# Differential attention in a hybrid block: five score banks per map, with one run of keys given to either query tile by weights

## The diff under test

A map takes five score banks instead of six. Keys lie in four runs of four tiles, and run 0 is scored for tile a, runs 0, 1 and 2 for tile b. The fourth run is a spare: on cores 0 to 3 it holds tile b's last four tiles, on cores 4 to 7 the second four tiles of tile a. The queries for it are a weighted sum of both tiles' queries with weights 0 and 1 that the host gives per core. Its maxima and sums go to tile a or tile b by an added strike of -1e30 and a 0/1 weight, and its value product has columns of its own in PSUM and is added to tile a or b with the same weights. A head now has five score units, eight exponentials, four combines and five groups of turns, and both tiles of a head are read, squared, normed, turned and split together. The turned outputs use the bank of the turns. The reciprocal of the row sum moves from the read of the output to the square and the norm. The order of the work on every engine in attention is written anew, with chunks of the output projection at other places. In the projections, the loads of x for group 1 stand ahead of the rope table, ScalarE copies two value tiles earlier among the splits of x, and the first scores stand at other places among the last value products.

```diff
-UNITS_PER_HEAD = 6
-GROUPS_PER_HEAD = 6
-ITEMS = 2 * DH
+RUNS = 4
+SPARE = 3
+UNITS_PER_HEAD = 5
+EXPS_PER_HEAD = 8
+GROUPS_PER_HEAD = 5
+PIECES_PER_HEAD = 4
+OF_B, OF_A, OF_SPARE = 0, 1, 2
+RUN_A, RUN_2, RUN_3, RUN_01 = range(4)
+CHOICES = 3 * RUNS
...
+def unit_runs(u):
+    if u == 2:
+        return [(0, 0, 0), (1, 0, 0)]
+    m = u // 3
+    return [(m, 0, 1), (m, 1, 1)] if u in (0, 3) else [(m, 2, 1), (m, SPARE, 2)]
+EXPS = [(0, 0, 2, 0, RUN_01, OF_B), (1, 0, 1, 0, RUN_2, OF_B), (1, 1, 1, 0, RUN_3, OF_SPARE), (2, 0, 1, 0, RUN_A, OF_A),
+        (2, 1, 1, 1, RUN_A, OF_A), (3, 0, 2, 1, RUN_01, OF_B), (4, 0, 1, 1, RUN_2, OF_B), (4, 1, 1, 1, RUN_3, OF_SPARE)]
+def exps_through(n):
+    h, u = divmod(n, UNITS_PER_HEAD)
+    return EXPS_PER_HEAD * h + max(i for i, e in enumerate(EXPS) if e[0] == u) + 1
+GROUP_FIRST = (0, 4, 8, 12, 0)
+GROUP_PIECE = (0, 1, 1, 2, 3)
+def out_units_beside(h, g):
+    if h < DH - 2:
+        return [2 * h, 2 * h + 1] if g == GROUPS_PER_HEAD - 1 else []
+    if h == DH - 2:
+        return [EARLY + 2 * (g - 3), EARLY + 2 * (g - 3) + 1] if g >= 3 else []
+    return [EARLY + 4 + 2 * g, EARLY + 5 + 2 * g] if g < 4 else []
...
-    PAIRS = (2, 0, 4)
+    PAIRS = (4, 2, 0)
...
-    def score_bank(unit):
-        return PAIRS[unit % 3]
-    def probs_of(item):
-        return (probs_b if slot_of(item) == 1 else probs_a)[item // 2 % 2]
+    def score_bank(n):
+        return PAIRS[(n + 1) % 3]
...
                 if g == 0:
+                    for c in range(KC):
+                        load_x(1, c)
+                        if c in (2, 4):
+                            load_xn(7 + (c - 2) // 2)
                     load_rope_k(1)
-                    for c in range(2):
-                        load_x(1, c)
-                    load_xn(7)
-                    load_xn(8)
-                    for c in range(2, KC):
-                        load_x(1, c)
                 else:
...
+            def o_scale(h):
+                pool.wait_ge(o_squared, 2 * h + 2)
+                both = slice(2 * h, 2 * h + 2)
+                step(pool.tensor_scalar(o_rstd[:, both], o_ss[:, both], 1.0 / VD, EPS, ALU.mult, ALU.add))
+                step(pool.tensor_tensor(o_rstd[:, both], o_rstd[:, both], half[:, :].broadcast_to([P, 2]), ALU.pow))
+                if h >= 1:
+                    pool.wait_ge(o_turned, h)
+                for s in range(2):
+                    pool.tensor_scalar(o_norm[:, s, :], o_row[:, s, :], o_rstd[:, 2 * h + s:2 * h + s + 1], o_scale_col(h, s),
+                                       ALU.mult, ALU.mult).then_inc(o_normed, 1)
...
+            for h in range(DH):
+                for u in out_units_beside(h, GROUPS_PER_HEAD - 1) if h < DH - 2 else []:
+                    lo_early(u)
+                o_scale(h)
...
+            def exp(h, i):
+                u, first, banks, m, col, of = EXPS[i]
+                act.wait_ge(bias_ready, 2 * h + m + 1)
+                if h >= 2 and i == 0:
+                    act.wait_ge(turned, GROUPS_PER_HEAD * (h - 1))
+                b = score_bank(UNITS_PER_HEAD * h + u) + first
+                if u == 2:
+                    to = probs_a[h % 2][:, m, :]
+                else:
+                    run = 2 * (u % 3) + first
+                    to = probs_b[h % 2][:, m, run * HT:(run + banks) * HT]
+                act.activation(to.rearrange("p (a n) -> p a n", a=banks), ps[:, b:b + banks, :], ACT.Exp,
+                               bias=of_map(bias, h, m, 3)[:, of:of + 1],
+                               accum_out=of_map(sums, h, m, RUNS)[:, col:col + 1]).then_inc(exped, 1)
...
+            def o_square(h, s):
+                act.wait_ge(o_read, 2 * h + s + 1)
+                if h >= 1 or s >= 1:
+                    act.wait_ge(o_squared, 2 * h + s)
+                act.activation(o_junk[:, :], o_row[:, s, :], ACT.Square, scale=o_scale_col(h, s),
+                               accum_out=o_ss[:, 2 * h + s:2 * h + s + 1]).then_inc(o_squared, 1)
+            def o_hi(h):
+                act.wait_ge(o_turned, h + 1)
+                act.activation(mix_hi[:, :, 4 + h, :], ps[:, TURN_BANK, 0:2 * P].rearrange("p (s n) -> p s n", s=2), ACT.Copy)\
...
-                for c in range(KC - 2):
+                for c in range(KC):
                     hi_x(g + 1, c)
-                    if g == 0 and c in (2, 4):
-                        square(7 + (c - 2) // 2)
-                copy_v(PER_GROUP * g + 2)
-                copy_v(PER_GROUP * g + 3)
-                hi_x(g + 1, KC - 2)
-                hi_x(g + 1, KC - 1)
+                    if c == 4:
+                        copy_v(PER_GROUP * g + 2)
+                        copy_v(PER_GROUP * g + 3)
+                    if g == 0 and c >= KC - 2:
...
+            for i in range(4):
+                exp(0, i)
             copy_v(TILES - 2)
             copy_v(TILES - 1)
+            for i in range(4, EXPS_PER_HEAD):
+                exp(0, i)
+            for h in range(DH):
+                more = h + 1 < DH
+                for g in range(GROUPS_PER_HEAD):
+                    copy_a(GROUPS_PER_HEAD * h + g)
+                    if g == 0 and h >= 1:
+                        o_square(h - 1, 0)
+                        o_square(h - 1, 1)
+                    for i in ((0,), (1, 2), (3,), (4, 5), (6, 7))[g] if more else ():
+                        exp(h + 1, i)
+                    if g == 2 and h >= 1:
+                        o_hi(h - 1)
+                    for u in out_units_beside(h, g):
                         hi_tail(u)
+            o_square(DH - 1, 0)
+            o_square(DH - 1, 1)
...
+            def spare_queries():
+                dve.wait_ge(q_copied, 4)
+                dve.wait_ge(swa_turned, 2 * GROUP)
+                dve.tensor_scalar(qs_spare[:, :, :], qs[:, 0, :, :], spare_of_a, None, ALU.mult).then_inc(q_spare_made, 1)
+                dve.wait_ge(q_spare_made, 1)
+                dve.scalar_tensor_tensor(qs_spare[:, :, :], qs[:, 1, :, :], spare_of_b, qs_spare[:, :, :], ALU.mult, ALU.add)\
+                    .then_inc(q_spare_made, 1)
+            def top_of(h, u):
+                n = UNITS_PER_HEAD * h + u
+                b = score_bank(n)
+                dve.wait_ge(scored, n + 1)
+                if u in (0, 3):
+                    to = of_map(tops, h, u // 3, RUNS)[:, RUN_01:RUN_01 + 1]
+                    dve.tensor_reduce(to, ps[:, b:b + 2, :], AX.XY, ALU.max).then_inc(topped, 1)
+                elif u in (1, 4):
+                    to = of_map(tops, h, u // 3, RUNS)[:, RUN_2:RUN_3 + 1]
+                    dve.tensor_reduce(to, ps[:, b:b + 2, :], AX.X, ALU.max).then_inc(topped, 1)
+                else:
+                    to = tops[:, 2 * h * RUNS:2 * (h + 1) * RUNS].rearrange("p (m a) -> p m a", m=2)[:, :, RUN_A]
+                    dve.tensor_reduce(to, ps[:, b:b + 2, :], AX.X, ALU.max).then_inc(topped, 1)
+            def bias_of(h, m):
+                dve.wait_ge(topped, UNITS_PER_HEAD * h + (3, 5)[m])
+                of = choice[:, 0:CHOICES].rearrange("p (a n) -> p a n", a=3)
+                sum_wait(dve.tensor_tensor(of, of_map(tops, h, m, RUNS).unsqueeze(1).broadcast_to([P, 3, RUNS]),
+                                           strike.rearrange("p (a n) -> p a n", a=3), ALU.add))
+                dve.tensor_reduce(of_map(bias, h, m, 3), of, AX.X, ALU.max, negate=True).then_inc(bias_ready, 1)
...
+            def factor_of(h):
+                dve.wait_ge(exped, EXPS_PER_HEAD * (h + 1))
+                dve.wait_ge(bias_ready, 2 * (h + 1))
+                of = choice[:, :].rearrange("p (m a n) -> p m a n", m=2, a=3)
+                for m in range(2):
+                    last = dve.tensor_tensor(of[:, m], of_map(sums, h, m, RUNS).unsqueeze(1).broadcast_to([P, 3, RUNS]),
+                                             weights.rearrange("p (a n) -> p a n", a=3), ALU.mult)
+                sum_wait(last)
+                sum_wait(dve.tensor_reduce(totals[:, :].rearrange("p (m a) -> p m a", m=2), of, AX.X, ALU.add))
+                inverse = recip[:, 2 * h * 3:2 * (h + 1) * 3]
+                sum_wait(dve.reciprocal(inverse, totals[:, :]))
+                sum_wait(dve.scalar_tensor_tensor(factor[:, 3 * h:3 * h + 3], inverse[:, 3:6], neg_lam[:, 0:1], totals[:, 0:3],
+                                                  ALU.mult, ALU.mult))
+            def combine(h, piece):
+                of = 3 * h + (OF_B, OF_B, OF_SPARE, OF_A)[piece]
+                dve.scalar_tensor_tensor(piece_of(h, piece, 0), piece_of(h, piece, 1), factor[:, of:of + 1], piece_of(h, piece, 0),
                                          ALU.mult, ALU.add).then_inc(combined, 1)
+            def o_read_of(h):
+                dve.wait_ge(attended, GROUPS_PER_HEAD * (h + 1))
+                if h >= 1:
+                    dve.wait_ge(o_normed, 2 * h)
+                own = [ps[:, O_BANK, n * VD:(n + 1) * VD] for n in range(3)]
+                for s in range(2):
```

(224 more changed lines are left out.)

255 lines of the change are left out of this document (41 added, 214 removed).

## The program it belongs to

```python
def diff_attention(q, k, v, lam, subln_g, lambda_init):
    ...
    key_chunk = jnp.arange(s) // CHUNK
    def block(args):
        qi, idx = args
        q_chunk = (idx * Q_BLOCK + jnp.arange(Q_BLOCK)) // CHUNK
        sc = jnp.einsum('bhqd,bhkd->bhqk', qi, kt).astype(jnp.float32) * (HEAD_DIM ** -0.5)
        mask = key_chunk[None, :] <= q_chunk[:, None]
        sc = jnp.where(mask[None, None], sc, NEG)
        p = jax.nn.softmax(sc, axis=-1).reshape(b, h, 2, Q_BLOCK, s)
        a = p[:, :, 0] - lam * p[:, :, 1]
        return jnp.einsum('bhqk,bhkv->bhqv', a.astype(vt.dtype), vt)
    o = lax.map(block, (qb, jnp.arange(nqb)))
    o = o.transpose(1, 0, 3, 2, 4).reshape(b, s, h, DIFF_V_DIM)
    o = rms_norm(o, subln_g) * (1.0 - lambda_init)
    return o.reshape(b, s, h * DIFF_V_DIM)

def reference(x, w_in, ...):
    ...
    mixed = jnp.concatenate([out_a, out_b], axis=-1) @ w_out[l]
    x = x + rms_norm(mixed, norm_mix_post[l])
    h = rms_norm(x, norm_ffn_pre[l])
    f = (jax.nn.silu(h @ w_gate[l]) * (h @ w_up[l])) @ w_down[l]
    x = x + rms_norm(f, norm_ffn_post[l])
```

## Baseline

| what | value |
|---|---|
| time, median of 3 runs | 527.55 us (526.57 to 528.07) |
| profiled execution, its own time | 525.57 us |
| its span on the slowest core | 523.9 us |
| TensorE busy | 506.0 us, 97% of the span |
| VectorE / ScalarE busy | 291.2 / 290.8 us, 56% each |
| 250 to 300 us: TensorE / VectorE / ScalarE busy | 49.89 / 37.90 / 34.86 us |
| mean granted TensorE clock in that stretch | 1.00 |
| TensorE's waits in all: high part of x; values; probs_b; low part of x; ring | 7.2; 1.8; 1.4; 1.2; 0.2 us |
| one exponential of 1024 columns / read of its sum | 1114 / about 200 ns |
| short steps on the way to the factor | 148 to 507 ns each |

### Its profile

The page is one execution under the profiler, slowest core; times in us unless marked ns, Lnnn a source line. Parts: engine busy times, 40 slices in busy tenths (PEclk is TensorE's granted clock), DMA queues, the critical chain, the costliest instruction groups (busy, mean ns, idle before and its releaser), DMA issues.

```text
span 523.9 us, 8420 instructions; the slowest of 8 cores (520.8 to 523.9 us)
## 1 busy us (share of the span) xinstructions
PE 506.0 (97%) x2543; PEld 407.5 (78%) x2543; DVE 291.2 (56%) x473; ACT 290.8 (56%) x533; POOL 71.8 (14%) x114
## 2 busy tenths in 40 slices
PE   4999999899999999998999999999999999999995
PEld 3898877787887778765777788878888888888884
DVE  3817891655604560424697777845657554468514
ACT  4745542972765385474667666855926537056411
POOL 1012250733005000300033212100000000000001
PEclk9999999999999999999999999999999999999998
DMA  7965949422702240102700302659566676656602
GB/s 216 315 219 137 276 143 230 133 80 63 215 5 102 61 121 20 43 19 71 251 2 1 122 2 83 201 145 300 182 191 187 183 188 184 193 179 194 191 18 81
DMA packets 37157, 72.61 MB, mean 139 GB/s; under 512 B 4213, under 2 KB 6005, under 8 KB 37114
## 3 DMA queue, kind: packets, MB, share of 16 engines
q1 hardware_dynamic: 37114, 72.07, 46.3%
HBM read 71.01 MB, written 1.05 MB: 138 GB/s over the span
## 4 chain that ended last, share of the span: by engine, by line
PE 87%; DMA 5%; DVE 2%; issue 2%; ACT 2%; SPq 1%; DVEq 0%; POOLq 0%; ACTq 0%; POOL 0%
PE ps L1349 22%; PE ps L1351 22%; PE ps L1350 22%; PE ps L1514 5%; PE ps L1540 4%; DMA xt_raw<-xt 3%; PE ps L1524 2%; DMA xn_sb<-xn 2%; PE ps L1359 2%; PE ps L1362 2%; PE ps L1365 2%; PE ps L1509 1%; PE ps L1611 1%; PE ps L1472 1%; PE ps L1496 1%
## 5 line engine op out<-in xcount | busy, mean ns | idle before, releaser
L1148 DVE SCALAR_TENSOR_TENSOR ring_lo<-ring_raw,columns,ring_hi 128x512 fp32r<-128x512 f32 x96 | 66.3, 750 | 16.0 <-ACT ring_hi L771 16.0
L1349 PE MATMUL ps<-ring_hi,h_hi 128*128 128x512 f32 x176 | 69.0, 392 | 0.0
L771 ACT ACTIVATE ring_hi<-ring_raw,columns 128x512 fp32r<-128x512 f32 x96 | 62.3, 722 | 11.5 <-DMA ring_raw<-w_gu 11.3
L1351 PE MATMUL ps<-ring_hi,h_lo 128*128 128x512 f32 x176 | 68.6, 390 | 0.0
L1350 PE MATMUL ps<-ring_lo,h_hi 128*128 128x512 f32 x176 | 68.5, 389 | 0.0
L1349 PE MATMUL ps<-wkv_hi,xt_hi 128*128 128x512 f32 x128 | 51.1, 399 | 0.0
L1351 PE MATMUL ps<-wkv_hi,xt_lo 128*128 128x512 f32 x128 | 49.9, 390 | 0.0
L1350 PE MATMUL ps<-wkv_lo,xt_hi 128*128 128x512 f32 x128 | 49.9, 390 | 0.0
L692 ACT ACTIVATE keys<-turns 32x512 f32<-32x512 f32 x64 | 40.2, 628 | 8.2 <-POOL turns L570 7.3
L1349 PE MATMUL ps<-xt_hi,wkv_hi 128*128 128x512 f32 x96 | 39.6, 412 | 1.2 <-DVE xt_lo L960 1.2
L1349 PEld LDWEIGHTS ps<-ring_hi,h_hi 128*128 128x128 f32 x176 | 33.0, 188 | 7.2 <-issue 0.4
(11 more groups left out here) (184 smaller groups left out, 979.2 us busy)
## 6 DMA issues: line engine op xcount, KB each, us to landing
ring_raw<-w_gu SPq DMA_DIRECT2D x88, 256.0 KB, 3.8
ring_raw<-w_down SPq DMA_DIRECT2D x44, 256.0 KB, 3.3
xn_sb<-xn SPq DMA_DIRECT2D x17, 512.0 KB, 6.2
xt_raw<-xt SPq DMA_DIRECT2D x32, 256.0 KB, 4.4
ring_raw<-w_out SPq DMA_DIRECT2D x12, 256.0 KB, 7.2
wkv_raw<-w_kd SPq DMA_DIRECT2D x8, 256.0 KB, 7.0
own_raw<-w_dq SPq DMA_DIRECT2D x8, 256.0 KB, 7.6
own_raw<-w_qa SPq DMA_DIRECT2D x8, 256.0 KB, 3.3
```

Source lines behind the costliest of these rows:

```text
L771: act.activation(hi, raw, ACT.Copy, scale=gain).then_inc(tail_hi_done, 1)
L1148: dve.scalar_tensor_tensor(lo, raw, gain, hi.bitcast(F32), ALU.mult, ALU.subtract).then_inc(tail_split, 1)
L1349: pe.matmul(to, a_hi, b_hi, start=first, stop=False)
L1351: return pe.matmul(to, a_lo, b_hi, start=False, stop=last)
```

## Measured

The edit cost 5.3% of the run time.

The changed kernel takes 554.8 us (554.25 to 555.23) where the kernel before takes 527.1 us beside it: 27.75 us more, a ratio of 1.0528 with a 95% interval of 1.0500 to 1.0555. The forecast was slower, 534 us, with a range up to 542. The direction held; the size was missed by 21 us.

What follows compares the result with a forecast made beforehand. TensorE was taken to bind in attention, with the new order making it and VectorE take turns: 20 us of waits and 1 in the tail, against 12 saved and 1 to 2 returned, given as +6 to +7; 534 us expected, between 523 and 542.

Steps and rivals of the forecast that it cites:

- Less work for TensorE, 12 us: Attention: one score unit, mask pair, turn and value group fewer per head, 3.0 us each, 12 us over four heads.
- The waits of heads 1 and 2: Attention: TensorE idles near 5.5 us for the read, 1 for squares, 2 for the split; 8 to 9 us per head.
- The first head: Start of attention: the prediction gave no wait for this head, only for heads 1, 2 and the last.
- The last head and the tail: End of attention: about 3 us of waits in the last head, perhaps 1 us before the turn of normed rows.
- The clock: TensorE in attention: the prediction had no term for a lower granted clock.
- The projections: Projections ahead of attention: the new orders may return 1 to 2 us of waits.
- 20 + 1 less 12 less 1 to 2: Whole kernel: 20 us given back in attention, 1 in the tail, 12 saved, 1 to 2 returned; given as +6 to +7.

## Looking back

### Why the forecast had the direction and missed the size

**The main cause.** In attention the change makes TensorE and VectorE wait for each other. A head needs three score units before its first bias; VectorE then takes maxima, factor, four combines and another bias in one queue, and the read of the last head's output, on which TensorE's first value group waits, stands behind them. In one head of the changed kernel TensorE waits 8.75 us in a cycle of 26.3 us, where a head took 17.6 us before. Order and amount both count. The same instructions in a better order (the read moved ahead of the third maximum, the split of the turned output ahead of the fifth, TensorE's score units and turns and ScalarE's squares moved to match) took 541.0 us instead of 554.8, maxima over a quarter of the columns 543.2, both together 534.6. VectorE's 52% of the span hides how little slack it has: in a head it keeps 13.5 us of work (13.6 before), while TensorE's falls from 17.4 to 14.3.

"PSUM — Partial Sum Buffer" in the Trainium skill, section "Engine vs sequencer instructions", states that ScalarE's and VectorE's queues are strict FIFO. This trace agrees: the first value group of head 1 waited 3.19 us for a read that was last in a row of 11.5 us, and in the better order, where the read stands earlier, those waits fell from 6.4 to 1.0 us.

**Less work for TensorE, 12 us: right, and swallowed.** The forecast took 3.0 us off each head. The stages of the changed kernel add up with that saving, 14.3 us of TensorE work in a head instead of 17.4. In the kernel with the better order and the shorter maxima, at a clock of 1.00, a cycle less its waits is 14.7 us.

**The waits of heads 1 and 2: right in all, one term too high.** The forecast laid out VectorE's queue from the first score unit to the read (11 us; 11.7 in the trace), with 5.5 us of waits up to the first value group, then 1 us for the squares ahead of the exponentials, then 2 us for the split of the turned output, 8 to 9 us in all. The trace has 8.75 and 8.8 us: 6.5 and 5.8 up to the first value group, of which 3.0 and 2.4 are for combined maps and not for the read; 0 and 0.6 for the exponentials behind the squares; 2.2 and 2.4 around the split.

**The first head: missed.** The forecast had no wait there. The trace has 5.2 us between the end of the value projection and the first score unit of head 2: 1.65 for an exponential that frees a score pair, 0.26 and 1.8 for combines, 1.48 for another exponential. That chain was never followed unit by unit, as it was for head 1: the term stood at nothing without a reason given.

**The last head and the tail: somewhat low.** 3 + 1 us were forecast, 6.1 measured: 4.3 in the last head (2.2 for combined maps, 0.8 for the low part of a weight, 1.4 for the split) and 1.8 at the turn of the normed rows. A chunk of the output projection covers only 1.37 us by the distance of its starts (six products at 0.228 us); the 0.39 us that the duration column shows for each would make it 2.3 us.

**The clock: not in the sum at all.** It is the largest term that the forecast lacked. Before, TensorE had one wait in attention, 1.4 us at its first turn, and its granted clock was 1.00. In the changed kernel the clock falls to 0.50 in the 3.19 us wait and stays there for 6.6 us, so eight products that took 1.06 us take 2.05. Over attention it averages 0.84, and 14.0 us of the stages are stretched products. With idle products in the waits the clock stayed at 1.00 and the kernel took 548.3 us: that is 6.5 to 7.5 us of the loss. The rest of the stretching turned back into waiting: a cycle shrank from 26.3 to 24.6 us, though 3.2 us of it had been stretched products.

"TensorE: Matmul & The Clock Gate" in the Trainium skill, section "HAM oscillation — how this bites in real kernels", describes this pattern, a wait before every tile after which the tile starts at the lower clock, and puts the cost at the throttled time times one half. By that rule the estimate here would be 15.2 us: a mean clock of 0.84 over 95 us is some 30.4 us at half clock, and half of that is the cost. The pattern agrees with this trace; the cost measured by holding the clock up was 6.5 to 7.5 us, and the measurement decides.

**The projections: low.** 1 to 2 us were forecast. The two changes in loads and copies alone, on the kernel before, gave 4.1 us (523.6 us); in the changed kernel's own trace TensorE waits 1.9 us less in the projections.

Put together: +28.9 us of waits and +14.0 us of stretched products, less 12.2 of work, less 3.3 of waits that the kernel before had more in the projections and at its first turn, make +27.4 us, against +27.75 measured. The forecast had 21 us of waits and none of the clock. Its own terms, 20 + 1 less 12 less 1 to 2, add up to +7 to +8 us, not to the +6 to +7 it gave; that slip is 1 us of the 21 it missed by.

What stays open: whether an order exists in which five banks per map beat six. The best one tried, with all the work, was at 541.0 us. In it TensorE still waits 9.3 us for combined maps, and whether that can be avoided with three score pairs was not tried. Nor was the order of GpSimd's splits, which run beside the first combine of a head (see the last section).

### What to carry to other kernels

When a change takes work off the bound engine, write out the queue of its helper for one full cycle, with the first and last cycle as well, and mark what the bound engine waits for: a helper busy half of the time can still set the pace if the result that is needed stands last in its queue. Compare the helper's work in one cycle with the bound engine's new work, and not with the span: here 13.5 us against 14.3. If TensorE comes to wait in every round, as here by 8.75 us in 26.3, add a term for the clock, and bound it between nothing and the whole stretching, since stretched products can overlap with the helper's queue. A filling that keeps an engine busy may use only resources that are free at that moment; here one that was not made 5.8 us waits of its own.

### What the hardware did that was not expected

The clock fell about 1.1 us before the end of a wait of 3.19 us and stayed at 0.50 for 6.6 us, twice as long as the wait. The length of a wait alone does not say whether that happens: behind waits of 2.15 and 2.24 us in the same head the clock was 1.00; soon after one of 1.80 us in head 0 and behind one of 2.23 us in head 2 it was 0.50. Products of an identity matrix, 0.24 us each, kept the clock at 1.00 through the same stretches, and the kernel took 6.5 us less.

The first combine of a head took 1.65 us in both full cycles of the changed kernel, where the others of its shape there, and the first combine of head 0, took 0.74 to 0.75 us. In both, GpSimd ran two splits of 128x512 beside it (267.68 to 270.17 us and 293.19 to 295.68 us), and none ran beside the one of head 0. The kernel with the same instructions in the better order shows the same, 1.65 us in the same two heads with the same splits. The combine ends a wait of TensorE (2.15 and 1.62 us), and the last step of the factor, just ahead of it, took 0.84 and 0.64 us there against 0.22 us in head 0; so 1.3 to 1.5 us a head may hang on them. That the splits are the cause was not tested.
